# Identity products on TensorE ahead of three norms and four S5 contributions

**Profile.** The page is one execution under the profiler, slowest core; times in us unless marked ns, Lnnn a source line. Parts: engine busy times, 40 slices in busy tenths (PEclk is TensorE's granted clock), DMA queues, the critical chain, the costliest instruction groups (busy, mean ns, idle before and its releaser), DMA issues.

```text
span 3038.6 us, 46315 instructions
## 1 busy us (share of the span) xinstructions
PE 2887.9 (95%) x18667; PEld 2539.3 (84%) x18667; DVE 1952.2 (64%) x4039; ACT 1063.0 (35%) x1500; POOL 500.0 (16%) x424
## 2 busy tenths in 40 slices
PE   5799999999999999889998999999999999999998
PEld 2588889978788999879987987987888999987777
DVE  4489986765587765657786684764587773245443
ACT  1444443233424223233324344234334223323332
POOL 2034432300053110004453000000052000000000
PEclk7899999999999999999999999999999999999999
DMA  9889996731196898696695443652495664321133
GB/s 375 331 297 363 367 340 219 259 113 49 54 335 230 230 266 288 250 341 226 244 337 214 145 160 122 217 190 101 146 337 202 224 217 157 128 90 50 56 125 138
DMA packets 243542, 648.13 MB, mean 213 GB/s; under 512 B 22656, under 2 KB 56160, under 8 KB 217728
## 3 DMA queue, kind: packets, MB, share of 16 engines
q1 hardware_dynamic: 215184, 524.58, 49.5%
q0 software_dynamic: 28144, 120.59, 11.0%
HBM read 573.07 MB, written 71.97 MB: 212 GB/s over the span
## 4 chain that ended last, share of the span: by engine, by line
PE 78%; DMA 8%; DVE 6%; ACT 3%; DVEq 1%; issue 1%; POOL 1%; ACTq 1%; SPq 0%; POOLq 0%
PE bank L374 38%; PE bank L378 20%; DMA raw<-in_ada_w 3%; PE bank L1005 3%; PE bank L999 3%; PE bank L1020 2%; DMA raw<-in_mla_w_in 2%; PE bank L1046 1%; PE bank L2745 1%; PE bank L1024 1%; DMA s_in_dram<-arena 1%; ACT hT_hi L665 1%; DVE w_lo L594 1%; PE bank L1620 1%; DVE arena L2332 1%
## 5 line engine op out<-in xcount | busy, mean ns | idle before, releaser
L578 ACT ACTIVATE w_hi<-raw 128x2048 fp32r<-128x2048 f32 (+2 forms) x349 | 519.7, 1507 | 1133.6 <-PE bank L374 593.9
L374 PE MATMUL bank<-hT_hi,w_hi 128*128 128x384 f32 x2592 | 877.7, 339 | 8.8 <-ACT scratch L1109 4.3
L374 PE MATMUL bank<-hT_hi,w_lo 128*128 128x384 f32 x2592 | 868.5, 335 | 0.0
L374 PE MATMUL bank<-hT_lo,w_hi 128*128 128x384 f32 x2592 | 868.3, 335 | 0.0
L594 DVE TENSOR_TENSOR w_lo<-raw,w_hi 128x2048 fp32r<-128x2048 f32 (+2 forms) x290 | 481.8, 1680 | 428.6 <-ACTq L579 425.8
L374 PEld LDWEIGHTS bank<-hT_hi,w_hi 128*128 128x128 f32 x2592 | 488.2, 188 | 22.3 <-issue 15.7
L374 PEld LDWEIGHTS bank<-hT_lo,w_hi 128*128 128x128 f32 x2592 | 488.5, 188 | 0.3
L374 PEld LDWEIGHTS bank<-hT_hi,w_lo 128*128 128x128 f32 x2592 | 488.1, 188 | 0.0
L378 PE MATMUL bank<-w_hi,hT_hi 128*128 128x512 f32 x1056 | 413.9, 392 | 9.3 <-DVEq L595 9.0
L378 PE MATMUL bank<-w_lo,hT_hi 128*128 128x512 f32 x1056 | 411.8, 390 | 0.0
L378 PE MATMUL bank<-w_hi,hT_lo 128*128 128x512 f32 x1056 | 411.8, 390 | 0.0
(11 more groups left out here) (350 smaller groups left out, 2867.4 us busy)
## 6 DMA issues: line engine op xcount, KB each, us to landing
raw<-in_ada_rows SPq DMA_DIRECT2D x128, 1024.0 KB, 6.0
raw<-in_ada_w SPq DMA_DIRECT2D x64, 1024.0 KB, 8.9
raw<-in_mla_w_in SPq DMA_DIRECT2D x64, 768.0 KB, 7.3
raw<-in_gla_w_in SPq DMA_DIRECT2D x48, 1024.0 KB, 5.1
raw<-in_mla_w_in SPq DMA_DIRECT2D x40, 1024.0 KB, 5.2
raw<-in_mla_w_out SPq DMA_DIRECT2D x32, 1024.0 KB, 5.4
raw<-in_s_w_in SPq DMA_DIRECT2D x32, 1024.0 KB, 8.1
s_out_dram<-arena POOLq DMA_DIRECT2D x32, 512.0 KB, 5.9
```

The source lines that it names most:

```text
L374: mm = nc.tensor.matmul(banks[m][0:width, 0:TOK], wp[:, k, at:at + width], hp[:, kt, :], start=(first and n == 0), stop=(last and n == 2))
L578: nc.scalar.activation(dst, src_, ACT.Copy)
```

**Old kernel.**

| what | value |
| --- | --- |
| median of 3 runs | 3035.57 us (3029.62 to 3038.33) |
| the profiled execution, its own time | 3040.45 us |
| span of its profile | 3038.6 us |
| PE (TensorE matmul) busy | 2887.9 us, 95% |
| DVE (VectorE) busy | 1952.2 us, 64% |
| ACT (ScalarE) busy | 1063.0 us, 35% |
| PE's share of the chain that ended last | 78% |
| DMA, mean | 213 GB/s |
| mean granted TensorE clock | 0.98 |

**Reference program.**

```python
for l in range(DEPTH):                       # DEPTH = 4
    shift, scale, gate = ada_modulation(cond, ada_w[l], ada_b[l])
    h = rms_norm(x, norm_pre[l]) * (1.0 + scale) + shift     # the norm of each layer
    o = mixer[l % 3](h, ...)
    x = x + gate * rms_norm(o, norm_post[l])

# inside the S5 mixer, for each of two directions:
bu = jnp.einsum('gnp,blgp->blgn', b_bar, u)  # the contributions to the states
bu = bu.at[:, edge].add(a_bar * h0)
_, states = lax.associative_scan(combine, (a, bu), reverse=reverse, axis=1)
y = jnp.einsum('gpn,blgn->blgp', cmat, states).real
```

**Modification.**

`pe_keep_busy` multiplies the 128x128 identity by itself, n times, into one stretch of a PSUM bank; nothing reads these products, since the stretch is written again next. In the norms of layers 1, 2 and 3 it does so 6, 3 and 4 times ahead of the wait for the root of tile 0, 1 and 2. In the contributions of k = 12 to 15 it does so 6 times, once the banks are free; the wait for the weights now stands behind the wait for the banks and the products.

```diff
+        def pe_keep_busy(out, n):
+
+            for _ in range(n):
+                nc.tensor.matmul(out, ident[:, :], ident[:, :], start=True, stop=True, skip_group_check=True)
+
         def pe_norm(pe, l):
...
             for t in range(NT):
+                if l != layers[0]:
+                    pe_keep_busy(turned_tile(3, NT - 1), (6, 3, 4)[t])
                 pe.wait_ge(diag_ready, NT * (parked(l) - 1) + t + 1)
...
         def pe_contributions(pe, k):
 
 
-            pe.wait_ge(wk_in[k % 4], 16 * (k // 4 - 1))
             if k >= 10:
                 pe.wait_ge(fwd_taken, k - 9)
                 pe.wait_ge(bwd_taken, k - 9)
-            elif k == 8:
+                if k >= 12:
+                    pe_keep_busy(banks[2 * (k % 2)][:, 0:P], 6)
+            pe.wait_ge(wk_in[k % 4], 16 * (k // 4 - 1))
+            if k == 8:
                 pe.wait_ge(u_in, 16 * (ST + 2) * 4)
```

**Outcome.** New time over old: 1.0031, so close to no change.

| | median | range | executions |
| --- | --- | --- | --- |
| before | 3036.33 us | 3029.62 to 3047.82 | 20 |
| after | 3047.53 us | 3040.75 to 3056.97 | 20 |

The ratio is 1.0031, with a 95% interval from 1.0021 to 1.0042: by it the change makes the kernel slower by about 9.4 us (6.4 to 12.8 us); the two medians lie 11.2 us apart. The predicted range ended at 3042 us, and the chance given to slower by over 0.3% was 0.03.

A forecast was written before the change was run, and what follows sets the result against it. TensorE was taken to set the end, 95% busy and most of the chain of waits. Norms about 1.5 us lost plus contributions zero, on 3035.6 us, gave 3037 us, range 3031 to 3042 us.

The forecast's parts named there:

- Norms: Norms of layers 1 to 3: six products fit the first wait, seven others cost time; about 1.5 us lost in sum.
- Contributions: Contributions k = 13 to 15: held clock against products ahead of k = 15; 0.2 us gained to 1.4 us lost, zero taken.
- The 1.4 us: Ahead of contribution k = 15: six identity products at full clock, 0.234 us each, stand in the way of an earlier end.
- the zero that was taken: Contributions: net effect set at zero, from a range of 0.2 us gained to 1.4 us lost.
- strongest way to slower: All 63 products: none fits into a wait, adding 14.7 us, 3050 us; slower by over 0.3% was given 0.03.

**Why the prediction was wrong.**

The prediction held that the products in the norms cost 1.5 us more than the clock gives back, that those in the contributions come out even, and that the rest of the kernel keeps its time: 3037 us. The kernel took 3047.5 us, slower by 9.4 us.

**The main cause.** The identity products add more work to TensorE than the held clock takes off, and the idle time that they were to use up hardly shrank, since other waits grew. In the traces of the kernel before and after the stretch from the layer-1 norm to the end of the program grew by 10.4 us: 14.9 us of it are the products, the other work takes 5.0 us less because the clock is higher, and TensorE's idle time is 59.0 us instead of 58.4 us. The waits ahead of the norms' turns did shrink, from 7.7 to 3.0 us, but waits in two later stages grew by more than that. In a second trace with the whole change, and 51 more products in layer 0, the products added 13.7 us, the clock gave back 7.8 us, idle time fell by 3.6 us, and the same stretch was 2.3 us longer; so how much idle time is won differs by several us from one execution to the next.

No single place carries the loss. Without the norms' 39 products the ratio is 1.0002 (0.9986 to 1.0018) instead of 1.0031 (1.0021 to 1.0042), which is clear of noise. Without the contributions' 24 it is 1.0014 (0.9999 to 1.0029), and without only the six ahead of the last contribution, k = 15, 1.0012 (1.0000 to 1.0024); these two are not clear of the whole change. The layer-1 norm's products alone gave 1.0009 (0.9993 to 1.0024), all but these 1.0020 (1.0004 to 1.0035).

**Norms: the mechanism was right, and the size about right.** It was forecast that the six products ahead of tile 0 fit into the wait, and that the seven others cost more than the held clock gives: 0.3 us, 0.3 us and 0.9 us lost in layers 1, 2 and 3. Measured, from the first turn to the first projection: 15.50 to 15.43 us, 14.56 to 14.49 us, 14.88 to 15.43 us, 0.4 us lost in all. But the clock does not fall in every execution: without products the layer-1 norm lasted 14.57 us in one trace where the clock held and 15.49 to 15.50 us in three where it fell, the layer-2 norm 13.64 to 13.68 us in three and 14.56 us in one, the layer-3 norm 14.86 to 14.88 us in three and 15.44 us in one. Against the means of these four the products lose 0.2, 0.6 and 0.4 us, 1.2 us in all, near the 1.5 us forecast. In the layer-1 norm the held clock is worth 0.93 us (15.50 to 14.57 us), and the products cost 0.86 us (14.57 to 15.43 us).

**Contributions: the range was too narrow at its lower end.** From a gain of 0.2 us to a loss of 1.4 us was forecast, with zero taken. The stage from k = 8 to the first output product went from 29.8 to 32.65 us, 2.8 us. The 1.4 us priced the six products ahead of k = 15 at the full clock; behind the wait of 3.24 us ahead of k = 14 they ran at 1.2 GHz and took 2.75 us, and k = 14, the products and k = 15 together took 8.34 us, where without these six they took 6.55 us. In three other traces with the same products ahead of k = 15 the clock held or recovered, they took 1.60 us, and the stage lasted 29.6 to 30.2 us; without any products in it, it lasted 29.7 to 31.0 us in five traces. So the zero that was taken held in three traces of four, and the fourth lost 2.8 us, by whether the clock was low in k = 14.

The Trainium skill, "TensorE: Matmul & The Clock Gate", section "What's actually happening", says that the clock follows how busy TensorE has been of late and is low by default. The traces agree in kind: behind a wait of 2.63 us ahead of k = 14 the clock held where six products stood ahead of that wait, and was low where none did. They also show that the length of a wait does not decide it alone: in the layer-2 norm without products the clock fell behind a wait of 2.14 us in one trace and held behind waits of 2.13 to 2.14 us in three. The products fill only the front of a wait, and what is left of it is idle as before: with six products in it, the clock still fell in the wait of 3.24 us.

**The step that failed: that what fits into a wait costs nothing, and that nothing else moves.** The sum took 1.5 us, stopped at the two places of the change, and put the effect on every other stage at nothing, without a reason. In the trace after, the norms and the contributions grew by 3.2 us together, and two stretches without any product in them by more than twice as much: the S5 gate stage, where TensorE alternates projections with the contributions of k = 0 to 7, by 5.3 us (136.0 to 141.3 us), and the outputs by 3.2 us (78.7 to 81.9 us). All other stretches together became 1.3 us shorter. In the gate stage the weights of one contribution land late, TensorE waits 2.57 us instead of 0.41 us, and the clock stands at 0.50 from 1135 to 1138 us. The small transfers that spread u over partitions run at the same time, and in the trace after they start later, counted to the first contribution (6.1 us ahead of it instead of 8.2 us); the timeline of GpSimd before, then after, the store of u and the first transfers behind it:

```profile
1108.12 0.79 POOL L2557 DMA_DIRECT2D s_u_dram<-arena  x1 [11.34 <-DVEq L2897]
1115.48 1.27 POOL L2562 DMA_DIRECT2D arena<-s_u_dram  x2 [6.58 <-DMA s_u_dram<-arena]
```

```profile
1105.06 0.78 POOL L2564 DMA_DIRECT2D s_u_dram<-arena  x1 [11.34 <-DVEq L2906]
1114.51 1.27 POOL L2569 DMA_DIRECT2D arena<-s_u_dram  x2 [8.67 <-DMA s_u_dram<-arena]
```

The store took 2.1 us longer, and the spread moved by as much towards the weights' transfers. Over all eleven traces the two go together: the three in which the spread starts earliest (7.8 to 8.2 us ahead of the first contribution) have the shortest gate stages, 135.7 to 136.4 us, and three of the four longest, 140.6 to 141.3 us, are those in which it starts latest (5.7 to 6.2 us ahead); the fourth, 140.4 us, is an exception with 7.4 us. That a late spread makes these weights late is read from the traces, not tested by itself.

**What stays open.** Whether the change causes the longer gate stage, or makes it likelier. With products of 128 columns in the layer-1 norm it lasted 140.4 to 141.3 us in four traces and 135.7 and 136.4 us in two; without products there, 136.0 to 138.3 us in four. That moved instruction fetches decide it is refuted: with the fetches put back by 51 products far ahead it lasted 135.7 us in one trace and 140.9 us in another, by the same TensorE instructions up to there. That they bring part of the time lost in all is not excluded: the whole change with these 51 was 1.0026 (1.0013 to 1.0038), but the 51 lengthen the norm of layer 0 by 5 us or more, and no run has them alone; 13 products in layer 0 alone, which move the fetches too, gave 1.0011 (0.9998 to 1.0023). The outputs' growth lies in idle time of TensorE (8.3 to 12.2 us) that ends each time 2.2 to 2.6 us after a block of instructions has begun to come in; the stage's length went from 76.6 to 81.9 us between the traces with products of 128 columns and those without, 83.0 us with 2 columns, and no run isolates it.

**The chances.** Within 0.3% was given 0.94. The forecast's own terms were small, and in the norms that was true, but the uncertainties that it priced were whether a product fits into a wait and whether the clock falls in the contributions, not whether stages that wait for transfers would change by 5 us. Its strongest way to slower, that no product fits into a wait and 63 of them add 14.7 us, was wrong as it was put, since six fitted into each norm's first wait, but its sum is near the 14.9 us that the products did add to TensorE's work.

**What to carry to other kernels.**

Work that only keeps TensorE's clock up is priced at both clocks and set against what the clock gives back (here 0.86 us against 0.93 us in a norm), and against how often the clock falls without it (in the layer-2 norm in one trace of four). Put none where the data is there already. Products in the measured waits alone were not tried here, so whether they would pay is not shown; a wait that is filled is not yet time won, since other waits can grow by as much (idle time 58.4 us before, 59.0 us after). Where a stage lives on late transfers, a change of its neighbours by a few microseconds needs the trace of several executions, since one stage differed by 5 us between executions of the same instructions.

**What the runs showed of the hardware.**

- A product of the 128x128 float32 identity with 2 columns takes nearly as long as with 128: six took 2.72 us against 2.75 us at the low clock, and 1.50 us against 1.60 us at the full one. The Trainium skill, "TensorE: Matmul & The Clock Gate", section "LDWEIGHTS (loading the stationary operand)", has the time of a weight load go by the columns of the stationary operand, which are 128 in both; the traces agree with that: a weight load of the identity took 0.192 us (median) in both runs.
- The two kinds differ in what they do for the clock: where the clock was low in k = 14, k = 15 took 2.07 us behind six products of 128 columns, and 3.63 us behind six of 2 columns, which had lasted as long.
- TensorE's short instructions can outrun their supply: between 1288 and 1385 us it sat idle for 8.3 us before and 12.2 us after, up to 2.7 us at a time, with no engine and no awaited transfer in the profile to end it, while its instructions came in blocks of 16 KB beside transfers of up to 444 GB/s. Each of these 15 idle times ended 2.2 to 2.6 us after such a block had begun to come in. That the supply is the cause is read from these times; no run changed it alone.
